# A hybrid backbone layer with a 32-expert FFN: the first expert's first block put in front of the loop, the tokens' root and shift moved, the tail of the SSD mixer reordered

## The diff under test

- The blocks 20 to 23 of `ada_w` (`ada_rows(5)`) come behind `w_out` 0 to 2 in the stream, and their product behind the sum of squares `yss`. `cB`, the product of the shift and the router's weights, stands behind `oy`; its bank also takes the shift as a column.
- `wo_block(0)` stands behind the transposes `rT` and `xt`. The products of `oy` are issued in pairs of heads, which write different halves of the bank's partitions.
- Tokens are copied out as they are; the selection matrix holds the root in place of 1, and the eviction to `hg` adds the shift. The matmuls, copies and GpSimd additions of the spread shift `shB` are gone.
- The first item, which is always expert 0's, stands in front of the loop. Its tokens are chosen from `posm`, its bias is added with a constant, and the rest of the item table is made between its steps. The bias of the down product is added in it, over 128 rows (the others cleared) where 32 rows were read.
- Expert 0's weights all wait for the mixers, in the order of slots 4 to 11, 0 to 3; before, slots 0 to 3 stood first in the queue.
- ScalarE runs one-element activations (`warm`) that load the next function's table ahead of its use. `both`, which made TensorE wait for its own product before it released a slot, is gone: the queue waits for the bank's count.

```diff
-STREAM = ([("ada", b) for b in range(8)] + [("win", b) for b in WIN_ORDER] + [("ada", b) for b in range(8, 24)]
-          + [("wout", b) for b in range(4)])
+STREAM = ([("ada", b) for b in range(8)] + [("win", b) for b in WIN_ORDER] + [("ada", b) for b in range(8, 20)]
+          + [("wout", b) for b in range(3)] + [("ada", b) for b in range(20, 24)] + [("wout", 3)])
...
-            for c in range(0, NSLOT, 2):
+            sp.wait_ge(S("mixers_done"), 1)
+            for c in list(range(FR, NSLOT, 2)) + list(range(0, FR, 2)):
                 if c < FR:
-                    sp.wait_ge(slot_read, max(LAST_USE[c:min(c + 2, FR)]) + 1)
-                if c < FR <= c + 1 or c == FR:
-
-                    sp.wait_ge(S("mixers_done"), 1)
+                    for n in LAST_USE[c:c + 2]:
+                        wait_read(sp, n)
                 dst, src = chunk(0, c)
                 sp.dma_start(dst, src).then_inc(loaded[c], 16)
...
+            warm(ACT.Sqrt)
             root("gss", grs.rearrange("p a t -> p (a t)"), 1.0 / 64)
...
-            ring.wait_filled(act, "at4")
-            copy_out("ar5", ada_sb[5], bank("ar5")[:, 0:256])
-
-
-            for i in range(2):
-                copy_out(f"shB{i}", shB[:, 512 * i:512 * (i + 1)], bank(f"shB{i}"))
...
+            warm(ACT.Sqrt)
             act.wait_ge(S("yz_ready"), 1)
             link(nc.scalar.activation(fin5[1], fin5[0], ACT.Square), "ysq_ready")
             root("yss", fin5[2][:, 0, :], 1.0 / 256)
+            copy_out("ar5", ada_sb[5], bank("ar5")[:, 0:256])
...
-            act.wait_ge(S("r2_ready"), 1)
-            act.wait_ge(S("z_full"), 1)
-            for i in range(4):
-                a, h = divmod(i, 2)
-                nc.scalar.activation(h2TM[:, a, 512 * h:512 * (h + 1)], psum[:, 4 + i, :], ACT.Identity,
-                                     scale=r2[:, a:a + 1]).then_inc(S("z_scaled"), 1)
+            warm(ACT.Exp)
             act.wait_ge(S("lmax_ready"), 1)
             for a in range(2):
                 ins = nc.scalar.activation(gate[:, a, :], lg[:, a, :], ACT.Exp, bias=nmax[:, a:a + 1])
             link(ins, "gate_exp")
+            act.wait_ge(S("z_full"), 1)
+            for i in range(4):
+                a, h = divmod(i, 2)
+                nc.scalar.copy(h2TM[:, a, 512 * h:512 * (h + 1)], psum[:, 4 + i, :]).then_inc(S("z_copied"), 1)
...
+            def gated(n):
+
+                act.wait_ge(S("gclip_ready"), n)
+                nc.scalar.activation(es, eg, ACT.Sigmoid, scale=ALPHA).then_inc(S("sig_ready"), 1)
+                gathered(n + 1)
+
+            def down(n):
+
+                act.wait_ge(S("at_full"), n)
+                nc.scalar.copy(aT.rearrange("p i h c -> p (i h c)"), psum[:, 2, :]).then_inc(S("aT_ready"), 1)
+                act.wait_ge(S("d_full"), n)
+                act.wait_ge(S("sc_full"), n + 1)
+                nc.scalar.copy(ey, psum[:, 3, :]).then_inc(S("y_ready"), 1)
+
             gathered(1)
+            warm(ACT.Sigmoid)
+            gated(1)
+            down(1)
             act.wait_ge(S("ids_ready"), 1)
             n_items = act.value_load(ids[0:1, NI:NI + 1], min_val=2, max_val=NI - 3)
...
-            mod_out(5, 6)
...
+            ring.wait_filled(dve, "cB")
+            v.tensor_copy(shiftP.rearrange("p (q j) -> p j q", j=2), bank("cB")[:, NE:NE + 8].rearrange("p (j q) -> p j q", j=2))
+            emptied(add(cB, bank("cB")[:, 0:NE], rbias), "cB")
             ring.wait_emptied(dve, "yss")
...
+            mod_out(5, 6)
...
+            def chosen(position):
+
+                for a in range(2):
+                    ins = v.tensor_scalar(Ssel[:, a, :], con("iota"), position(a), r2[:, a:a + 1], ALU.is_equal,
+                                          ALU.mult)
+                ins.then_inc(S("s_ready"), 1)
+
+            def select(col):
+                chosen(lambda a: posI[:, a, bass.ds(col, 1)])
...
+            def turned(n):
+
+                dve.wait_ge(S("ht_full"), n)
+                v.tensor_tensor(hg, psum[:, 3, :].rearrange("p (i h c) -> p i h c", h=2, c=CAP),
+                                shiftP.rearrange("p (h i) -> p i h", h=2).unsqueeze(3).to_broadcast([P, 4, 2, CAP]),
+                                ALU.add).then_inc(S("hg_ready"), 1)
...
+            chosen(lambda a: posm[:, a, 0:1])
...
+            turned(1)
...
+            dve.wait_ge(S("hgt_full"), 1)
+            chosen(lambda a: posI[:, a, 3:4])
+            dve.sem_inc(S("Ecol_ready"), 1)
+            expert(2)
+            dve.sem_inc(S("gu_emptied"), 1)
+            dve.sem_inc(S("gt_chain"), 1)
+            dve.sem_inc(S("gt_ready"), 1)
             n_items = dve.value_load(ids[0:1, NI:NI + 1], min_val=2, max_val=NI - 3)
-
-
-            dve.sem_inc(S("gu_emptied"), 1)
...
-            ada_rows(5)
-            ada_turn(5)
             def wo_part(b_, o):
                 n = AT[("wout", b_)]
                 for k in (2 * b_, 2 * b_ + 1):
@@ -1865,26 +1898,6 @@
                 for o in range(KT):
                     ins = wo_part(b_, o)
                 ins.then_inc(slot_read, 1)
-
-            ring.wait_emptied(pe, "at5")
-            pe.wait_ge(S("router_in"), 32)
-
-            def shift(k):
-                return mod[:, 24 + k, 0:1].to_broadcast([P, P])
-
-            for i in range(2):
-                b = start(f"shB{i}")
-                for j in range(4):
-                    ins = mm(b[:, P * j:P * (j + 1)], shift(4 * i + j), ident, start=True, stop=True)
-                ring.mark_filled(ins)
-            b = start("cB")
-            for k in range(KT):
-                ins = mm(b[:, 0:NE], shift(k), rw[:, k, :], start=(k == 0), stop=(k == KT - 1))
-            ring.mark_filled(ins)
-            for name in ring.names[FOUR_FROM - 8:FOUR_FROM]:
-                ring.wait_emptied(pe, name)
-            ring.wait_emptied(pe, "fW")
-            wo_block(0)
 
 
             pe.wait_ge(S("rows_ready"), 1)
@@ -1899,6 +1912,10 @@
                 for j in range(3):
                     ins = transposed(b[:, P * j:P * (j + 1)], XC[:, j, P * a:P * (a + 1)])
                 ring.mark_filled(ins)
+            for name in ring.names[FOUR_FROM - 8:FOUR_FROM]:
+                ring.wait_emptied(pe, name)
+            ring.wait_emptied(pe, "fW")
+            wo_block(0)
...
             pe.wait_ge(S("SE_ready"), 1)
             b = start("oy")
-            for h in range(4):
-                q0, o0 = 64 * (h % 2), NLAT * (h // 2)
-                hs = slice(64 * h, 64 * h + 64)
+            for vt in range(2):
+                o0 = NLAT * vt
                 for a in range(2):
                     for d in range(2):
-                        mm(b[q0:q0 + 64, o0 + P * a:o0 + P * (a + 1)], xdt[:, a, d, hs], SEG[:, 4 * d + h, a, :],
-                           start=(d == 0), stop=False, skip_group_check=True)
+                        for h in (2 * vt, 2 * vt + 1):
+                            q0, hs = 64 * (h % 2), slice(64 * h, 64 * h + 64)
+                            mm(b[q0:q0 + 64, o0 + P * a:o0 + P * (a + 1)], xdt[:, a, d, hs], SEG[:, 4 * d + h, a, :],
+                               start=(d == 0), stop=False, skip_group_check=True)
                     for d in range(2):
                         for c in (2 * a, 2 * a + 1):
                             step = c if d == 0 else 3 - c
-                            ins = mm(b[q0:q0 + 64, o0 + CSZ * c:o0 + CSZ * (c + 1)], SE[:, d, step, hs],
-                                     ECR[:, 4 * d + h, CSZ * c:CSZ * (c + 1)], start=False, stop=(d == 1),
-                                     skip_group_check=True)
+                            for h in (2 * vt, 2 * vt + 1):
+                                q0, hs = 64 * (h % 2), slice(64 * h, 64 * h + 64)
+                                ins = mm(b[q0:q0 + 64, o0 + CSZ * c:o0 + CSZ * (c + 1)], SE[:, d, step, hs],
+                                         ECR[:, 4 * d + h, CSZ * c:CSZ * (c + 1)], start=False, stop=(d == 1),
+                                         skip_group_check=True)
+            ring.mark_filled(ins)
+            pe.wait_ge(S("router_in"), 32)
+            b = start("cB")
+            for k in range(KT):
+                ins = mm(b[:, 0:NE], mod[:, 24 + k, 0:1].to_broadcast([P, P]), rw[:, k, :], start=(k == 0),
+                         stop=(k == KT - 1))
+            for j in range(2):
+                for kk in range(2):
+                    ins = mm(b[64 * kk:64 * kk + 64, NE + 4 * j:NE + 4 * j + 4], ident[:, j::2], mod[:, 24 + kk:32:2, 0],
+                             start=True, stop=True, skip_group_check=True)
             ring.mark_filled(ins)
             pe.wait_ge(S("ysq_ready"), 1)
             b = start("yss")
             for a in range(2):
                 ins = mm(b[:, 0:NLAT], con("ones"), fin5[1][:, a, :], start=(a == 0), stop=(a == 1))
             ring.mark_filled(ins)
+            ada_rows(5)
 
 
...
-            pe.wait_ge(S("wo_full"), KT // 2)
```

(119 more changed lines are left out.)

228 lines of the change are left out of this document (82 added, 146 removed).

## What the kernel has to compute

```python
def reference(x, c, ctx, c_ctx, ...):            # x, ctx: (1, 256, 1024), DEPTH is 1
    m_l = _ada(silu(c), ada_w[0], ada_b[0])      # six rows of 1024: the modulation
    m_c = _ada(silu(c_ctx)[None], ada_w[0], ada_b[0])
    pl = _split_in(_modulate(_rmsnorm(x, norm_mix_g[0]), m_l[0], m_l[1]) @ w_in[0])
    pc = _split_in(_modulate(_rmsnorm(ctx, norm_mix_g[0]), m_c[0], m_c[1]) @ w_in[0])
    mix = concatenate([fourier(pl[0]), s5(pc, pl), gla(pc, pl), ssd(pc, pl)])
    x = x + m_l[2] * (mix @ w_out[0])
    h = _modulate(_rmsnorm(x, norm_ffn_g[0]), m_l[3], m_l[4])   # root r2, gain, shift m_l[3]
    f = moe_ffn(h, ...)
    x = x + m_l[5] * f
    return _rmsnorm(x, final_g)

def moe_ffn(h, router_w, router_b, w_gu, b_gu, w_dn, b_dn):     # 256 tokens, 32 experts, top 4
    top_logit, top_idx = top_k(h @ router_w + router_b, 4)
    gates = softmax(top_logit)
    # the tokens of each expert, in blocks:
    gu = xb @ w_gu[e] + b_gu[e]                  # w_gu[e]: (1024, 2048)
    gate, up = min(gu[:, 0::2], 7), clip(gu[:, 1::2], -7, 7)
    act = (up + 1) * gate * sigmoid(1.702 * gate)
    y = act @ w_dn[e] + b_dn[e]                  # w_dn[e]: (1024, 1024)
    # each token: the sum of its four y, weighted by gates
```

## The kernel as it stood

| what | value |
|---|---|
| time, 3 runs | median 1283.0 us (1280.76 to 1287.96) |
| the profiled execution: time, span | 1282.43 us, 1280.6 us |
| TensorE busy | 1172.0 us (92%) |
| VectorE busy, ScalarE busy | 346.7 us (27%), 208.6 us (16%) |
| moved by DMA over the span | 452.80 MB |
| DMA at 220 to 280 us | 1, 0 and 46 GB/s in each 20 us |
| DMA at 280 to 300, 300 to 320, 320 to 340 us | 264, 368, 180 GB/s |
| DMA at 340 to 400, 400 to 800, 800 to 1200 us | 429, 414, 428 GB/s |
| granted TensorE clock at 280 to 300, 300 to 320, 320 to 340, 340 to 400 us | 0.91, 0.50, 0.82, 1.00 |

### One profiled run, no edit

One profiled execution on the slowest core, in us unless ns is written; L12 is line 12 of the kernel. 1 busy time (PEld: TensorE's weight loads), 2 busy tenths in 40 slices (PEclk: granted clock), 3 DMA queues, 4 the chain that ended last, 5 costly groups with the idle time before them and its releaser, 6 DMA issues.

```text
span 1280.6 us, 16639 instructions
## 1 busy us (share of the span) xinstructions
PE 1172.0 (92%) x6601; PEld 515.3 (40%) x6602; DVE 346.7 (27%) x788; ACT 208.6 (16%) x314; POOL 48.6 (4%) x79
## 2 busy tenths in 40 slices
PE   4899988976999999999999999999999999999996
PEld 3466855754333333333333333333333333333332
DVE  1898943733111121111111121111121111111113
ACT  2222423211011111111111111111111111111111
POOL 1224010001000000000000000000000000000000
PEclk8899998976899999999999999999999999999999
DMA  9738586019699999999999959999999999999993
GB/s 368 213 86 109 155 308 263 1 39 385 276 427 429 430 427 429 428 428 429 428 428 429 427 241 429 430 427 428 429 428 429 428 428 429 428 428 429 428 428 133
DMA packets 52491, 452.80 MB, mean 354 GB/s; under 512 B 9316, under 2 KB 18066, under 8 KB 27762
## 3 DMA queue, kind: packets, MB, share of 16 engines
q1 hardware_dynamic: 47712, 445.76, 83.7%
q0 software_dynamic: 2512, 4.97, 2.6%
q10 hardware_dynamic: 2242, 1.73, 0.5%
HBM read 450.11 MB, written 2.33 MB: 353 GB/s over the span
## 4 chain that ended last, share of the span: by engine, by line
PE 48%; DMA 44%; DVE 5%; issue 1%; ACT 1%; SPq 0%; DVEq 0%; POOLq 0%; POOL 0%; ACTq 0%; PEldq 0%
DMA arena<-in_exp_w_gu_dram 42%; PE psum L2107 19%; PE psum L2131 7%; PE psum L1626 6%; PE psum L1557 3%; PE psum L1858 2%; DMA arena<-in_ada_w_dram 2%; PE psum L1590 1%; PE psum L2078 1%; PE psum L1721 1%; PE psum L2065 1%; DVE small L1526 1%; DVE small L1529 1%; DVE small L1522 1%; DVE small L1523 1%
## 5 line engine op out<-in xcount | busy, mean ns | idle before, releaser
L2107 PE MATMUL psum<-arena,small 128*64 128x512 f32 x2112 | 470.2, 597 | 36.6 <-DMA arena<-in_exp_w_gu_dram 36.6
L2107 PEld LDWEIGHTS psum<-arena,small 128*64 128x64 f32 x2112 | 145.3, 137 | 360.0 <-issue 282.4
L2131 PE MATMUL psum<-arena,small 128*64 128x512 f32 x1056 | 233.9, 595 | 0.0
L1522 DVE TENSOR_SCALAR small<-psum 128x512 f32<-128x512 f32 x33 | 22.8, 691 | 459.3 <-PE psum L2107 459.3
L2131 PEld LDWEIGHTS psum<-arena,small 128*64 128x64 f32 x1056 | 72.9, 137 | 142.8 <-issue 142.8
L902 ACT ACTIVATE small<-small 128x512 f32<-128x512 f32 x33 | 20.8, 630 | 508.9 <-DVE small L1522 508.9
L1496 DVE TENSOR_SCALAR small<-psum,ext 128x256 f32<-128x256 f32 x34 | 16.5, 484 | 284.8 <-PE psum L2071 284.8
L1626 PE MATMUL psum<-hbuf,arena 128*128 128x256 f32 (+1 forms) x240 | 79.3, 489 | 2.1 <-DVE hbuf L1020 1.2
L2078 PE MATMUL psum<-small 64*128 64x256 f32 x544 | 76.9, 402 | 1.3 <-DVE small L945 1.3
L2049 PE MATMUL psum<-proj,ext 128*64 128x512 f32 x272 | 65.9, 606 | 1.7 <-DVE ext L1484 1.7
L910 ACT COPY small<-psum 128x512 f32<-128x512 f32 x33 | 19.4, 586 | 263.5 <-PE psum L2131 263.5
(11 more groups left out here) (356 smaller groups left out, 829.9 us busy)
## 6 DMA issues: line engine op xcount, KB each, us to landing
arena<-in_exp_w_gu_dram SPq DMA_DIRECT2D x128, 2048.0 KB, 23.4
arena<-in_exp_w_dn_dram SPq DMA_DIRECT2D x64, 2048.0 KB, 21.7
arena<-in_ada_w_dram SPq DMA_DIRECT2D x24, 1024.0 KB, 10.0
arena<-in_w_in_dram SPq DMA_DIRECT2D x8, 1024.0 KB, 12.5
arena<-in_w_out_dram SPq DMA_DIRECT2D x4, 1024.0 KB, 9.3
arena<-s_lags POOLq DMA_DIRECT2D x16, 128.0 KB, 10.3
const<-const_dram SPq DMA_DIRECT2D x1, 1982.5 KB, 18.8
proj<-in_ctx_dram SPq DMA_DIRECT2D x2, 512.0 KB, 4.7
```

The costliest lines, as they stand in the source:

```text
L1522: v.tensor_scalar(eg2, gu[:, :, :, 0], LIMIT, None, ALU.min).then_inc(S("gclip_ready"), 1)
L2107: ins = mm(psum[q, b_, :], hg[:, c % 4, c // 4, :], slot(c)[:, 1024 * h + 512 * b_:1024 * h + 512 * (b_ + 1)], start=False, stop=(c == KT ...
L2131: ins = mm(psum[q, 3, :], aT[:, j % 4, j // 4, :], slot(8 + c)[:, 1024 * a + 512 * h:1024 * a + 512 * (h + 1)], start=(j == 0), stop=(j == ...
```

## Expected

The prediction took the expert-weight stream over DMA to bound the kernel from about 330 us on. Its terms, 18 us in the trunk and 14 us behind the mixers, sum to 32: 1283 - 32 = 1251 us, range 1243 to 1265.

## Measured

The kernel now needs 3.0% less time.

The changed kernel takes 1245.79 us (median of 4 runs, 1241.75 to 1247.11) against 1283.31 us beside it: ratio 0.9698, 95% interval 0.9663 to 0.9734, or 37.5 us less. The profiled execution's span fell from 1280.6 to 1244.1 us, by 36.5.

What follows compares the result with a forecast made beforehand.

Steps and rivals of the forecast that it cites:

- The bound: From about 330 us on the weight stream bounds the kernel: DMA at 414 to 429 GB/s, 29.4 us per expert.
- The trunk, 18 us: Up to the last mixer: it should end at about 257 us instead of 274.92, 18 us sooner.
- TensorE waits 11.1 us for the sixth modulation's weights: In the trunk ahead of `decl`: with this wait and products moved, `decl` comes at about 209 us instead of 226.15.
- Pairing the heads: At `oy`, late in the trunk: issuing its products in pairs of heads should give some 3.5 us.
- The table load ahead of `yss`: Late in the trunk: loading ScalarE's function table before the sum of squares should give 1.3 us.
- the 3 to 4 us to be given back by the moved modulation product: At `yss`: the moved product takes about 8 us against a gap of some 3.5, losing 3 to 4.
- Behind the mixers, 14 us: From the last mixer to expert 1's first chunks: 14 us gained, less whatever a lower clock takes.
- The read of expert 1's first chunks: Behind the mixers: TensorE reaches these chunks 68 us after them, where it had been 82.
- The read of slots 0 and 1: Behind the mixers: TensorE reads these weight slots 35 us after them, before 55.
- a lower clock in this stretch: In the item table's stretch behind the mixers: a lower clock may take some of the 14 us gain.
- What sets the stream: Behind the mixers: TensorE reaching expert 1's first chunks, 68 us behind them, sets the stream, not the first issue.
- The way to the other side: In the expert loop: the `hg` eviction stretching items by over 3.3 us would give about 1290 us; chance of slower 0.02.

## Afterwards

### Why the prediction was right, and where its reasons were not

The forecast was 1251 us, 1243 to 1265, faster with 0.95; measured were 1245.79 us. It had 18 us in the trunk and 14 behind the mixers; the traces have 23.0 and 13.5 (14.8 up to expert 1's first issue, less 1.3 lost at the slots of expert 0's down weights).

The main cause of the outcome, outright: the expert-weight stream, which bounds the rest of the kernel at 428 GB/s, ran 36.5 us ahead of before. It was first issued 34.0 us earlier (251.93 instead of 285.93) and stopped for 6 us instead of 14 between the first two experts. Of the 34.0, 13.5 us are only expert 0's first 8 MB asked for ahead of the last output part; without this, with the old load order, the stream did not stop at all and the kernel took 1244.1 us. Against that, the last `w_out` block and the biases (1.95 MB, 4.6 us at 428 GB/s) now move in the same time, and 1.3 us go at the down slots. By 360 us the stream had moved 15.6 MB more, which is 36.5 us at 428 GB/s; the span fell by 36.5. The larger part comes from the trunk (20.5 us up to the end of the output projection), the rest (17.3 us up to expert 1's first issue) from the way to the first gate-up. Making the item table between the first item's steps, and loading expert 0's weights early, gave hardly any.

**The bound.** It said that the loop is bound by DMA and that what counts is when the stream starts to run without a stop. Right: the loop's windows are the same before and after (414 and 413 GB/s at 400 to 800 us, 428 at 800 to 1200).

**The trunk, 18 us: mis-sized, 23.0.** The last mixer was to end 18 us sooner and did so 23.0. `decl`, the product behind the transposes, was put at 209 and came at 210.13, but not for the reason given. "TensorE waits 11.1 us for the sixth modulation's weights" reads the 11.11 us of DMA in the chain as a wait. TensorE's timeline of the kernel before has other work there and waits of 4.4 us in all:

```profile
199.06 1.07 PE L1590 MATMUL psum<-arena,ext 128*32 128x256 f32 x16 [0.46 <-DMA arena<-in_ada_w_dram]
201.49 1.07 PE L1590 MATMUL psum<-arena,ext 128*32 128x256 f32 x16 [1.37 <-DMA arena<-in_ada_w_dram]
204.06 1.79 PE L1590 MATMUL psum<-arena,ext 128*32 128x256 f32 x16 [1.50 <-DMA arena<-in_ada_w_dram]
206.93 1.93 PE L1590 MATMUL psum<-arena,ext 128*32 128x256 f32 x16 [1.08 <-DMA arena<-in_ada_w_dram]
```

With the sixth modulation product put back at its old place, the way from the glu products to `decl` took 22.7 us, against 17.9 changed and 29.4 before, and the kernel took 1251.92 us, 6.1 more.

Of the 16.0 us at `decl`, 4.6 were already there at the glu products, a term that the prediction left out: the queue now waits for the bank's count, and TensorE no longer waits 0.3 us for its own product at each input block. With these waits back in the changed kernel the GLA's reciprocal began at 195.73 instead of 191.58 us, but the time rose by only 0.8 us, inside the noise. The shift's products, 5.7 us before, cost nothing when put back alone (1243.6 us), since TensorE then waits for VectorE anyway. So the parts put back do not add up to the 20.5 us: the pairing of heads, the new place of the first output block and the clock in this stretch were not undone by a run.

**The tail of SSD.** Between `decl` and `oy` there are 1.8 us that no term had; 1.7 of them are 16 products behind `decl` that took 5.24 us and now 3.56. Pairing the heads was to give 3.5 us: `oy` took 5.2 instead of 8.5 us. The table load ahead of `yss` was to give 1.3: from `oy`'s end to the last mixer's it is 6.9 instead of 8.7. The Trainium skill, page "ScalarE: Activation LUTs", section "What ACT_TABLE_LOAD costs", gives about 1283 ns for such a load; the traces agree with 1.28 us. What failed in this part is the 3 to 4 us to be given back by the moved modulation product: it ran in 3.66 us at the full clock, not in the 8 us taken from a stretch at half clock, and ended at 252.15, with the mixers. In its place stands a wait that was not named: its first product frees slot 0, so the last `w_out` block is asked for only at 249.62, and the last output part starts 3.1 us behind the mixers instead of at once.

**Behind the mixers, 14 us: the size right, the reasons wrong.** The read of expert 1's first chunks was put at 68 us behind the mixers, from 82; it came at 69.2 (321.13, the issue that waits for it, less 251.9). The read of slots 0 and 1 was put at 35 us behind them and came at 40.3. On that way stand two waits that it did not name: 3.1 us for the last `w_out` block, and 3.1 us of the first gate-up for its weights.

The prediction credited the early loads, and the item table and the down bias no longer standing ahead of the first gate-up. With table, down bias, first item and load order all put back in their old order, the item still in front of the loop, the kernel took 1245.5 us, the time of the changed kernel within its interval. With the table and the down bias ahead of the first gate-up it was 1241.05, since in the changed kernel that gate-up waits 3.1 us for weights that were queued behind 8 MB and land at 285 us; 2.7 of the 4.7 us between the two were there before the kernels differ. With the old load order alone it was 1244.1.

What gains there is the way from the tokens' products to the first gate-up: 32.6 us before (292.66 to 325.30), 19.5 with table, item and load order as before. One part is shown: with the exponential and its table load behind the copies again, that way took 24.2 us, and the time rose from 1245.5 to 1251.13 us, with ranges that overlap. The remaining 8.4 us were not taken apart by a run. The traces of that run and of the kernel before place them: 1.4 us up to the table's first product, 1.4 in the table's products, 1.7 of waiting for the tokens' selection, which before stood in the loop behind the finished table, 2.5 in the down bias and 1.4 in the turn and bias products. The first of these is a gates' product of VectorE that took 1.69 us where it takes 0.23 now, while GpSimd added the spread shift:

```profile
294.05 4.64 POOL L636 TENSOR_TENSOR proj<-proj,conv 128x1024 f32<-128x1024 f32 x2 [4.11 <-ACT proj L883]
...
297.08 1.69 DVE L945 TENSOR_TENSOR ext<-ext 128x64 f32<-128x64 f32 x1 [3.71 <-ACT ext L887]
```

The Trainium skill, page "SBUF — State Buffer", section "SBUF: two separate sides", says that a VectorE operation with two inputs in SBUF and a GpSimd operation that reads SBUF exclude each other on a shared port; this row agrees, once: it ends with GpSimd's addition, at 298.7 us, and the next product of the same size, at 299.26, took 0.23. The traces also show the clock. The windows of before have TensorE busy for 3.60 and 6.05 of 10 us at 290 to 310 us and the clock at 0.50 from 300 to 320, and the down bias took 7.12 us; in the changed kernel it takes 3.65. The prediction feared a lower clock in this stretch; in the changed kernel it was 1.00 at 270 to 280 us, and 0.68 at 280 to 290, where TensorE waits for the weights.

**What sets the stream.** That TensorE's read of expert 1's first chunks sets the stream, and not the first issue, is wrong. The old load order alone brought that read, and with it expert 2's first issue, forward from 321.13 to 311.36 us, and the span fell by 2.4 us and not by 9.8, because a stream that already runs without a stop at 424 to 433 GB/s has nothing to gain from an earlier issue. What counts is the start of the stream plus all its stops.

**The way to the other side.** The eviction with the shift added was to be a danger above 3.3 us more; it takes 692 ns, as the plain copy did. The 3.3 us were too high in any case: by the prediction's own 28.0 us of an item against 29.4 us of its weights, 1.4 us more would have reached the bound.

### What to carry to other kernels

Where a stream of weights bounds the rest, keep a ledger of its start and its stops, in bytes moved up to a fixed time, and judge each change by it; work that fits ahead of a load that is still landing is free, and an earlier issue into a full queue is worth nothing. A DMA step in the chain is not a wait of the same length; look at the engine's own timeline. Undo the parts of a change one at a time: products that took 5.7 us where they stood cost nothing put back alone, and the interleaving that looked like the heart of the change gave next to nothing.

### What the runs showed of the hardware that was not expected

More work kept TensorE's clock up: 16 products whose results nobody reads, put into its waits, kept the granted clock at 1.00, and the next output block of 32 matmuls took 7.12 us. In six traces without them, with the same instructions and data, it took 7.49 to 9.13 us, and the clock from 200 to 205 us was 0.50 in the slowest and 0.89 to 0.94 in the three fastest. That is one trace with the added products, so the size is not settled. In the changed kernel the first eight gate-up matmuls, behind a wait of 3.1 us for weights, took 3.68 us; in the run with the old load order, without that wait, 1.94. Traces of stretches that are equal in the program thus differed by 1.6 us in one block and by 3.4 us at the end of the output projection (261.38 and 264.80, both with the old load order), and such a difference is no evidence for an edit elsewhere.
